# Attention probabilities normalized before they are turned, and values as the weights of the mixing products

## The edit

The probabilities are multiplied by the reciprocal of their sum on VectorE before they are turned, in place of the output after mixing. Mixing takes the values as the weights (64 columns) and the turned probabilities as the moving side (128 columns). It is done for two heads at once, the first in array columns 0 to 63, the second in columns 64 to 127, so that the output comes out turned already; a copy of 128 columns per pair takes it from PSUM, and the four transposes of the attention output and their wait are gone. The two high and low parts of it are made from that copy. The semaphore `softmax` counts the maximum and the scaled probabilities of each head.

```diff
--- before.py
+++ after.py
@@ -311,7 +311,9 @@
 
         W.rings["M"] = [[gk_place[i], *((late, late_parts)[i][:, j * CHUNK:(j + 1) * CHUNK] for j in range(3))] for i in range(2)]
         la = s["hT_raw"].rearrange("p (t c) -> p t c", t=NT)
+
         cat, opened = s["hT_raw"][:, 0:D], s["hT_raw"][:, D:D + GW]
+        att_T = cat[:, GW:D]
 
         a_place = xg
         codeT = a_place[0:RANK + 1, 0:SEQ]
@@ -400,7 +402,7 @@
         for c in range(2):
             W.used.update({C_KB[c]: (m["k_done"], 2 * c + 2), C_QB[c]: (m["q_done"], c + 1)})
         W.left.update({("T", t): (m["kx_done"], KD) for t in PREFIX})
-        W.left.update({("M", 0): (m["kx_done"], KD), **{("M", 1 + i): (m["mixed"], AH) for i in range(3)}})
+        W.left.update({("M", 0): (m["kx_done"], KD), **{("M", 1 + i): (m["mixed"], AP_) for i in range(3)}})
         for u, (n, t) in enumerate(units):
             if n != "kx":
                 W.used[n] = (m["unit_done"], plain[u])
@@ -617,7 +619,7 @@
                         A(la[:, t, :], place, ACT.Exp).then_inc(m["sufexp"], 1)
 
             def expo(h):
-                act.wait_ge(m["topped"], h + 1)
+                act.wait_ge(m["softmax"], 2 * h + 1)
                 A(probs[h % 2], probs[h % 2], ACT.Exp, bias=low[:, h:h + 1], scale=float(AD) ** -0.5,
                   accum_out=den[:, h:h + 1]).then_inc(m["exped"], 1)
 
@@ -633,9 +635,13 @@
                         .then_inc(m["o_summed"], 1)
 
             def cat_hi(g):
-                act.wait_ge(m["cat_done"], g + 1)
                 w = (CAT[g].stop - CAT[g].start) * P
-                A(catT[0][:, CAT[g], :].rearrange("p k t -> p (k t)"), ps[:, 7, 0:w], ACT.Copy).then_inc(m["catT_hi"], 1)
+                if g == 0:
+                    act.wait_ge(m["mixed_read"], AP_)
+                else:
+                    act.wait_ge(m["cat_done"], 1)
+                A(catT[0][:, CAT[g], :].rearrange("p k t -> p (k t)"), ps[:, 7, 0:w] if g else att_T, ACT.Copy)\
+                    .then_inc(m["catT_hi"], 1)
 
             for u in range(U):
                 if ATT <= u < ATT + 2 * AH and (u - ATT) % 2 == 0:
@@ -848,21 +854,23 @@
                 steps(V.tensor_tensor_reduce(
                     out=probs[h % 2], in0=score_place(h), in1=bias,
                     scale=1.0, scalar=LOWEST, op0=ALU.add, op1=ALU.max, accum_out=top[:, h:h + 1]))
-                TS(low[:, h:h + 1], top[:, h:h + 1], -float(AD) ** -0.5, None, ALU.mult).then_inc(m["topped"], 1)
+                TS(low[:, h:h + 1], top[:, h:h + 1], -float(AD) ** -0.5, None, ALU.mult).then_inc(m["softmax"], 1)
 
             def copy_pT(h):
                 dve.wait_ge(m["pT_done"], h + 1)
                 if h >= 2:
-                    dve.wait_ge(m["mixed"], h - 1)
+                    dve.wait_ge(m["mixed"], h // 2)
                 V.tensor_copy(probsT[h % 2].rearrange("p t q -> p (t q)"),
                               ps[:, 6:8, :].rearrange("p b c -> p (b c)")[:, 0:KEYTOK]).then_inc(m["pT_ready"], 1)
 
-            def output(h):
+            def normalize(h):
                 dve.wait_ge(m["exped"], h + 1)
                 steps(V.reciprocal(inv[:, h:h + 1], den[:, h:h + 1]))
-                dve.wait_ge(m["mixed"], h + 1)
-                TS(cat[:, GW + h * AD:GW + (h + 1) * AD], ps[:, 7, CW:CW + AD],
-                   inv[:, h:h + 1], None, ALU.mult).then_inc(m["mixed_read"], 1)
+                TS(probs[h % 2], probs[h % 2], inv[:, h:h + 1], None, ALU.mult).then_inc(m["softmax"], 1)
+
+            def output(i):
+                dve.wait_ge(m["mixed"], i + 1)
+                V.tensor_copy(att_T[:, i * P:(i + 1) * P], ps[:, 7, CW:CW + P]).then_inc(m["mixed_read"], 1)
 
             def kx_part(k):
 
@@ -901,7 +909,7 @@
             def cat_lo(g):
                 dve.wait_ge(m["catT_hi"], g + 1)
                 w = (CAT[g].stop - CAT[g].start) * P
-                TT(catT[1][:, CAT[g], :].rearrange("p k t -> p (k t)"), ps[:, 7, 0:w],
+                TT(catT[1][:, CAT[g], :].rearrange("p k t -> p (k t)"), ps[:, 7, 0:w] if g else att_T,
                    catT[0][:, CAT[g], :].rearrange("p k t -> p (k t)").bitcast(F32), ALU.subtract).then_inc(m["catT_lo"], 1)
 
             for u in range(ATT, U):
@@ -909,8 +917,9 @@
                 if h < AH:
                     if (u - ATT) % 2 == 0:
                         maximum(h)
-                        if h:
-                            output(h - 1)
+                        if h and h % 2 == 0:
+                            output(h // 2 - 1)
+                        normalize(h)
                     else:
                         copy_pT(h)
                 if units[u][0] == "kx":
@@ -924,7 +933,7 @@
                 if u == KX + KD + 2:
                     W.lo(dve, C_R + 1)
                 if u == ATT + 2 * AH:
-                    output(AH - 1)
+                    output(AP_ - 1)
             cat_lo(0)
             heads_roots()
             dve.wait_ge(m["opened"], 1)
@@ -1120,7 +1129,7 @@
 
             def score(i):
                 if i:
-                    pe.wait_ge(m["topped"], 2 * i)
+                    pe.wait_ge(m["softmax"], 2 * (2 * i - 1) + 1)
                 else:
                     pe.wait_ge(m["attn_ready"], NCHUNK * GH)
                     pe.wait_ge(m["k_ready"], AP_)
@@ -1137,10 +1146,11 @@
                     .then_inc(m["scored"], 1)
 
             def turn(h):
-                pe.wait_ge(m["exped"], h + 1)
+                pe.wait_ge(m["softmax"], 2 * h + 2)
                 if h:
                     pe.wait_ge(m["pT_ready"], h)
-                    pe.wait_ge(m["mixed_read"], h)
+                    if h >= 2:
+                        pe.wait_ge(m["mixed_read"], h // 2)
                 else:
                     pe.wait_ge(m["kend_ready"], len(PREFIX))
                 for t in range(KT_TILES):
@@ -1148,15 +1158,16 @@
                                                probs[h % 2][:, t * P:(t + 1) * P], ident[:])
                 last.then_inc(m["pT_done"], 1)
 
-            def mix(h):
-                pe.wait_ge(m["pT_ready"], h + 1)
-                if h:
-                    pe.wait_ge(m["mixed_read"], h)
-
-                pe.wait_ge(m["unit_copied"], KT_TILES * (1 + h // 4))
+            def mix(i):
+                pe.wait_ge(m["pT_ready"], 2 * i + 2)
+
+                pe.wait_ge(m["unit_copied"], KT_TILES * (1 + i // 2))
+
                 for t in range(KT_TILES):
-                    last = mm(ps[:, 7, CW:CW + AD], probsT[h % 2][:, t, :], v_att[:, t, h * AD:(h + 1) * AD],
-                              start=(t == 0), stop=(t == KT_TILES - 1))
+                    for j in range(2):
+                        h = 2 * i + j
+                        last = mm(ps[j * AD:(j + 1) * AD, 7, CW:CW + P], v_att[:, t, h * AD:(h + 1) * AD], probsT[j][:, t, :],
+                                  start=(t == 0), stop=(t == KT_TILES - 1), skip_group_check=True)
                 last.then_inc(m["mixed"], 1)
 
             def keys_by_x(k, out):
@@ -1189,7 +1200,7 @@
             def outputs(c):
 
                 if c == 0:
-                    pe.wait_ge(m["topped"], AH)
+                    pe.wait_ge(m["softmax"], 2 * (AH - 1) + 1)
                     pe.wait_ge(m["unit_copied"], plain[-1] - 2)
                     pe.wait_ge(m["state_ready"], GH)
                 for j in range(2):
@@ -1202,15 +1213,11 @@
                               skip_group_check=True)
                 last.then_inc(m["o_done"], 1)
 
-            def turn_cat(g):
-
-                if g == 0:
-                    pe.wait_ge(m["mixed_read"], AH)
-                    pe.wait_ge(m["pT_ready"], AH)
-                else:
-                    pe.wait_ge(m["o_ready"], GH)
-                    pe.wait_ge(m["catT_lo"], 1)
-                for i, k in enumerate(range(CAT[g].start, CAT[g].stop)):
+            def turn_heads():
+
+                pe.wait_ge(m["o_ready"], GH)
+                pe.wait_ge(m["mixed_read"], AP_)
+                for i, k in enumerate(range(CAT[1].start, CAT[1].stop)):
                     last = nc.tensor.transpose(ps[:, 7, i * P:(i + 1) * P], cat[:, k * P:(k + 1) * P], ident[:])
                 last.then_inc(m["cat_done"], 1)
 
@@ -1220,14 +1227,13 @@
                 if u >= ATT and (u - ATT) % 2 == 0:
                     if h < AH and h % 2 == 0:
                         score(h // 2)
-                    if 0 < h <= AH:
-                        mix(h - 1)
+                    if 0 < h <= AH and h % 2 == 0:
+                        mix(h // 2 - 1)
                 elif u >= ATT and h < AH:
                     turn(h)
                 if u == ATT + 2 * AH:
                     outputs(0)
                     outputs(1)
-                    turn_cat(0)
 
                 if u == 0:
                     pe.wait_ge(m["q_copied"], 2)
@@ -1278,7 +1284,7 @@
             for c in range(3):
                 project(c, 0, 4)
                 if c == 1:
-                    turn_cat(1)
```

(3 more changed lines are left out.)

## The computation

```python
def dilated_window_attention(q, k, v, window, dilation):
    ...
    scores = jnp.einsum('brnqhd,brnkhd->brnhqk', qb, kk).astype(jnp.float32) * (hd ** -0.5)
    ...
    lse = jax.nn.logsumexp(scores, axis=-1)
    probs = jnp.exp(scores - lse[..., None])
    o = jnp.einsum('brnhqk,brnkhd->brnqhd', probs.astype(v.dtype), vv)
    ...
    # then: x = x + jnp.concatenate([oa, ob], axis=-1) @ w_out[i]
```

## Baseline

| | us |
|---|---|
| median of 3 runs | 671.66 |
| lowest, highest | 669.73, 688.08 |
| the profiled execution, its own time | 667.51 |
| its span on the slowest core | 665.7 |
| spans of the 8 cores | 657.2 to 665.7 |

### Profiler output for the unedited kernel

One profiled execution on the slowest core, in us unless ns is written; L12 is line 12 of the kernel. 1 busy time (PEld: TensorE's weight loads), 2 busy tenths in 40 slices (PEclk: granted clock), 3 DMA queues, 4 the chain that ended last, 5 costly groups with the idle time before them and its releaser, 6 DMA issues.

```text
span 665.7 us, 7155 instructions; the slowest of 8 cores (657.2 to 665.7 us)
## 1 busy us (share of the span) xinstructions
PE 521.0 (78%) x2446; PEld 344.2 (52%) x2446; DVE 402.4 (60%) x902; ACT 296.2 (44%) x641; POOL 198.9 (30%) x154
## 2 busy tenths in 40 slices
PE   7999989999997938767767767777767765965673
PEld 6998889989997823323323323323323322422243
DVE  4964567455442398648548548548548568643376
ACT  5731736443255543542542542542543544533364
POOL 0000031160025833233333534333334443333200
PEclk8999989999999969998997998998998988999998
DMA  8843053430199979999999999999999999999971
GB/s 242 289 150 113 27 171 102 128 127 1 32 297 321 333 248 325 345 343 346 337 346 326 341 339 334 330 331 346 338 344 351 326 331 342 341 342 332 338 290 55
DMA packets 33494, 178.10 MB, mean 268 GB/s; under 512 B 3873, under 2 KB 10546, under 8 KB 13362
## 3 DMA queue, kind: packets, MB, share of 16 engines
q0 software_dynamic: 18432, 134.23, 59.1%
q1 hardware_dynamic: 14882, 43.29, 20.0%
q10 hardware_dynamic: 144, 0.14, 0.1%
HBM read 176.72 MB, written 0.52 MB: 266 GB/s over the span
## 4 chain that ended last, share of the span: by engine, by line
PE 41%; DMA 36%; DVE 12%; ACT 6%; issue 3%; POOL 1%; SPq 1%; DVEq 0%; POOLq 0%; ACTq 0%
DMA x_rows<-in_experts,x_expert 31%; PE ps L1691 12%; PE ps L962 7%; PE ps L971 5%; DVE x_rows L1582 4%; PE ps L990 4%; PE ps L1170 3%; DMA big_raw<-in_w_chunks 2%; PE ps L1265 2%; DVE w_L L194 2%; DMA m_late_raw<-in_w_chunks 1%; PE ps L1158 1%; DMA big_raw<-in_xT 1%; PE ps L1663 1%; DVE big L194 1%
## 5 line engine op out<-in xcount | busy, mean ns | idle before, releaser
L1691 PE MATMUL ps<-x_rows,x_diag 128*128 128x512 f32 x508 | 261.8, 643 | 102.7 <-ACT x_diag L1425 102.2
L1582 DVE CUSTOM_DVE_ANT_0 x_rows<-x_rows,xg 128x1024 f32<-128x1024 f32 x128 | 156.1, 1224 | 136.9 <-DMA x_rows<-in_experts,x_expert 136.3
L1384 POOL DMA_INDIRECT x_rows<-in_experts,x_expert x128 | 148.7, 1162 | 246.3 <-PE ps L1691 233.7
L1691 PEld LDWEIGHTS ps<-x_rows,x_diag 128*128 128x128 f32 x508 | 92.7, 201 | 227.1 <-ACT x_diag L1425 156.3
L1416 ACT ACTIVATE x_acts<-x_dots,s_norm 128x1 f32<-128x1 f32 x128 | 37.7, 294 | 211.0 <-DVE x_dots L1582 210.1
L962 PE MATMUL ps<-w_H,big 128*128 128x256 f32 x320 | 61.5, 288 | 0.0
L1425 ACT ACTIVATE x_diag<-s_ident,x_weight 128x128 f32<-128x128 f32 x127 | 51.0, 401 | 4.1
L1663 PE MATMUL ps<-big,hT 128*128 128x256 f32 x152 | 51.9, 423 | 0.2 <-issue 0.2
L962 PEld LDWEIGHTS ps<-w_H,big 128*128 128x128 f32 x320 | 51.0, 192 | 0.5 <-issue 0.3
L962 PE MATMUL ps<-w_L,big 128*128 128x256 f32 x160 | 45.2, 283 | 0.0
L1419 ACT ACTIVATE x_weight<-x_gate,x_acts 128x1 f32<-128x1 f32 x128 | 37.7, 294 | 4.2
(11 more groups left out here) (303 smaller groups left out, 821.8 us busy)
## 6 DMA issues: line engine op xcount, KB each, us to landing
w_L_raw<-in_w_chunks SPq DMA_DIRECT2D x13, 1024.0 KB, 8.3
big_raw<-in_w_chunks SPq DMA_DIRECT2D x8, 1024.0 KB, 10.4
big_raw<-in_xT SPq DMA_DIRECT2D x7, 512.0 KB, 12.1
big_raw<-in_x_before SPq DMA_DIRECT2D x6, 512.0 KB, 4.4
w_H_raw<-in_w_chunks SPq DMA_DIRECT2D x3, 1024.0 KB, 9.5
m_late_raw<-in_w_chunks SPq DMA_DIRECT2D x2, 1024.0 KB, 10.6
x_rows<-in_experts,x_expert POOLq DMA_INDIRECT x128, 13.3
m_k_raw<-in_w_chunks SPq DMA_DIRECT2D x1, 1024.0 KB, 9.7
```

Source lines behind the costliest of these rows:

```text
L1384: nc.gpsimd.indirect_dma_start(rows[i % RING][:], None, a["experts"], bass.IndirectOffsetOnAxis(ap=expert[:, i:i + 1], axis=0))\
L1582: V.tensor_tensor_reduce(out=u, in0=u, in1=xg[:], scale=1.0, scalar=0.0, op0=ALU.mult, op1=ALU.add, accum_out=dots[:, i:i + 1]).then_inc(m ...
L1691: last = mm(ps[:, 4 + half, :], diag[i % DIAG][:], rows[i % RING][:, D + half * BANK:D + (half + 1) * BANK], start=(i == 0), stop=(i == LA ...
```

## On the chip

Run time stayed within half a per cent, up by 0.46%.

The changed kernel took 673.55 us (median of 8 runs) against 670.51 us of the kernel before: 3.0 us slower. The ratio is 1.0046, with a 95% interval of 1.003 to 1.0063. It is inside 2%, and clearly on the slow side. Forecast were 0.5 us in the other direction.

What follows compares the result with a forecast made beforehand. The prediction took TensorE's chain to the last mixing product, which releases an output weight load, as the bound. Saving 3.4 us in mixing against 2.9 us of new waits gave 0.5 us earlier: 670.5 us, range 666.5 to 675.5 us.

Steps and rivals of the forecast that it cites:

- The column halves overlap, a pair costs 1.4 us: Mixing on TensorE: if the column halves overlap, a pair's 24 passes cost 1.4 us, four pairs 5.6 us.
- The price of 58 ns: Mixing in pairs: cost per pass, taken from narrow-weight products in array halves, 32 in 1.86 us.
- The way to the slow side that the prediction named: Mixing: halves not overlapping, 110 ns passes, pairs 10.6 us, kernel 3 to 4 us later, about 675 us; no separate chance.
- New waits of 2.9 us together: Ahead of turning: 0.7 us at head 3, head 5 alike, about 1.5 us at heads 0 and 1 together.
- the scaling of 768 columns: VectorE, between exponential and turning: about 1.0 us, estimated from 256 columns in 348 ns.
- 3.4 us saved in mixing: TensorE: seven counted heads of old mixing, 9.0 us, replaced by four pairs at 5.6 us.
- everything later hangs on that load, so the change is worth what it moves the last mixing product: Before the output projection: last mixing product frees the place for a weight chunk whose load takes 9.61 us.
- 0.5 us earlier, less than the spread: Whole kernel: 3.4 us saved against 2.9 us of new waits, a net gain below the spread of the runs.
- in the shadow of the weight load, worth nothing: Four turned tiles of the attention output: removing them was said to gain nothing, as they ran during the weight load.
- not on the path: Mixing of head 0, 1.28 us per head: lay while TensorE waited for head 1's exponential, so its removal was not counted.
- The stated time of 670.5 us: Whole kernel: the likeliest time, range 666.5 to 675.5 us, with a 0.96 chance of staying within 2%.

## Review

### Why the prediction was wrong

**The measured outcome and its main cause.** The kernel became 3.0 us slower (ratio 1.0046, 1.003 to 1.0063). The main cause that the runs show is TensorE's clock: the engine has less to do ahead of two waits that do not end earlier, idles longer in them, and then works on at 1.2 GHz. Idle time ahead of the turning of head 1 went from 0.53 to 2.24 us (1.86 us with the new scaling left out, so most of the growth is the mixing of head 0, which no longer stands there), and ahead of the output projection from 2.1 to 3.9 us on the mean. From the turning of head 1 to the next scores the changed kernel then took 5.16 to 5.21 us in place of 3.67 on 4 of 8 cores (on 1 of 8 in a second profile), and for the projection 15.5 to 16.9 us in place of 14.1 on 4 of 8 cores (8 of 8 in the second profile; 2 of 8 in the kernel before). With 16 useless products put into the two waits, and reciprocal and scaling left as they were, the changed kernel became 2.4 us faster (1.5 to 3.3, slowest of cores 0 to 3), which is 0.8 us below the kernel before on the same chip (0.1 to 1.5). In the profiles of the two the projection was 1.9 us shorter with the waits filled, mean of cores 0 to 3. How the gain divides between the two waits was not run separately.

**A second cause beside it.** In the same two profiles the first late weight chunk landed 0.9 us earlier after the last scores with the waits filled (mean of cores 0 to 3: 29.16 against 30.04 us), which the clock of the projection behind it cannot have done. In the changed kernel a 16 KB packet of instructions falls among the weight loads, and the third load takes 4.0 to 5.9 us to issue on all 16 cores of its two profiles; in the kernel before and in the filled one the packet comes ahead of the loads, and it takes 3.3 to 3.9 us on their 32 cores. So useless products change more than the idle time: they also move that packet. That the packet is what slows the load is argued from this coincidence alone; no run moved it by itself.

**The mechanism, over all profiles.** Counted on 52 cores in the eight profiles of the kernel before, the changed one and the variants. A long piece is a way from the turning of head 1 to the next scores of over 5.1 us in place of 3.7, or a projection of over 15.4 us in place of 14.1:

| idle time of TensorE | cores | of these, with a long piece behind it |
|---|---|---|
| ahead of head 1's turning: 0.5 us | 12 | 0 |
| 0.9 us | 16 | 0 |
| 1.9 us | 8 | 3 |
| 2.2 us | 16 | 5 |
| ahead of the projection: under 2 us | 19 | 2 |
| 2 to 3 us | 17 | 10 |
| 3 to 4 us | 8 | 6 |
| over 4 us | 8 | 8 |

On core 3 of the changed kernel the granted clock was 0.61 on the mean in the stretch behind the turning and 0.66 in the first 6 us of the projection, where it was 1.00 before. In every long piece the mean was below 1.00, from the turning to the next scores 0.60 to 0.76 and over a whole long projection 0.82 to 0.90. The Trainium skill, page "TensorE: Matmul & The Clock Gate", section on the HAM clock gate, says that the throttled state is the default and that activity releases it; the two levels it names, 1.2 and 2.4 GHz, are those that the traces show, and the counts above agree that idling brings the lower one back.

**"The column halves overlap, a pair costs 1.4 us."** The size came out, in part by luck. A pair took 1.46 us, 61 ns per pass, against 2.76 us for two heads one after the other. The Trainium skill, page "TensorEngine Tiling (Array Packing)", section Key Properties, says that different tiles of the array can load weights and multiply in parallel; the trace agrees, since these passes of 128 moving columns, alternating between the halves, went at 61 ns each, while the turning's passes of 128 moving columns over the whole array went at 110 ns (6 in 0.66 us). The price of 58 ns had been read from another form, with 64 rows and 32 moving columns, which says little about 128 rows and 128 moving columns; that it held is the luck. The way to the slow side that the prediction named, halves that do not overlap, did not come about; another one did. By the prediction's own terms that way would have cost 10.6 - 9.0 + 2.9 = 4.5 us, not 3 to 4.

**"New waits of 2.9 us together."** Right in kind, a little high in size. Taking reciprocal and scaling out of the changed kernel shortened the way to the last scores by 0.84 us at heads 0 and 1 and by 1.46 us at heads 3 and 5, together 2.3 us. One term was mis-sized: the scaling of 768 columns was put at 1.0 us and took 0.62 us. It had been scaled up from an operation that took 348 ns for 256 columns. The Trainium skill, page "VectorE: DVE Perf Modes", section on the tier table, puts a scaling of 4-byte data in SBUF at twice the rate of an operation on two tensors; here the two-tensor operations on 768 columns took 0.95 us, and the scaling less, 0.62.

**"3.4 us saved in mixing."** Right as time of TensorE, wrong in what it buys. Up to the last scores the mixing saved 2.46 us, and 1.04 us more came after that. The later part bought nothing. This is the first step that failed: the last mixing product was taken to release the load of the first late weight chunk, and "everything later hangs on that load, so the change is worth what it moves the last mixing product". The load stood behind seven other chunks in SyncE's queue, which are released by the last product of keys and inputs, and in the kernel before its issue came at 200.12 us on core 3, right behind the one ahead, 1.7 us after the mixing had ended. In the changed kernel mixing ended at the same time on this core (198.4 us) and the issue came at 201.56. A wait on two things had been read as a wait on the one that the program names. On core 0 of the kernel before the mixing did come last; on the other seven the issue came 0.5 to 1.7 us after it.

**"0.5 us earlier, less than the spread."** The second step that failed, and the one that turned the sign: every stretch was priced at 2.4 GHz. Work removed from TensorE ahead of a wait was booked as worth nothing ("in the shadow of the weight load, worth nothing") or as not on the path (the mixing of head 0). Both had a price: they kept the engine busy. With the two waits filled, the kernel was 0.8 us below the kernel before (0.1 to 1.5) on one chip and 0.1 us above it (1.0 below to 1.3 above) on another. That is compatible with the 0.5 us forecast and does not confirm it, as the fills also moved the packet of instructions. The stated time of 670.5 us, moreover, lies 1.2 us below the 671.66 us known for the kernel before, where the sum gave 0.5.

**What stays open.** The filled kernel was not timed beside the first measurement of 3.0 us. On the chip where the changed and the filled kernel were timed together the loss was 1.6 us (0.6 to 2.5, cores 0 to 3). Why the first loss was larger was not shown. How often the clock falls differs from profile to profile. And in the first profiles the stretch from the first gather of experts to their last product took 405.3 us in place of 402.4 (medians of the cores), in the second ones 403.2 in place of 402.4; no run explains the 2.9 us. The scaling alone, in the kernel before, cost 1.2 us (0.5 to 2.0), of which 0.85 us is seen as a later turning of head 1.

### What to carry to other kernels

Work taken off TensorE ahead of a wait that something else ends is not merely worthless: it can cost the clock of the stretch behind the wait. Before trusting such a saving, list the idle time ahead of each resumption and what it will be after the change; where it grows, try other useful products in the wait, or useless ones, and look at what else they moved. And a load that a semaphore names may be held by the queue it stands in: look at what the queue issued just before it, on several cores.

### What the runs showed of the hardware

- Idle times of 1.86 us already had a stretch at 1.2 GHz behind them on 3 of 8 cores, and 2.2 us on 5 of 16. On core 3 of the changed kernel TensorE had been busy for 7.28 of the 9 us around and ahead of that idle time. Whether it falls differs between cores that run the same program with the same idle time.
- With 128x64 weights in 4-byte floats and 128 moving columns, passes that alternate between the two column halves went at 61 ns each; 128x128 weights with 64 moving columns had gone at 107 ns. Twice the moving columns per pass, at little more than half the time.
- While the DMA engines were busy for 87 to 99% of the time, SyncE took 3.4 to 5.5 us for the issue of most 1 MB loads (core 3 of the kernel before, 0.55 us for two of the seven ahead of the late chunk); at 144.95 us, between other loads, it took 0.34 us. Under load the issuing queue itself becomes the wait.
- One 16 KB packet on an instruction queue among the weight loads went with a third load of 4.0 to 5.9 us to issue on 24 of 24 cores; with the packet ahead of the loads it was 3.3 to 3.9 us on 39 of 40 cores, once 4.4. Where the packet falls changed with products put into the program.
